# One contiguous run per partition for every DRAM transfer of a hybrid decoder layer

**Trace summary.** How to read it: one execution, slowest core, us unless ns; L and a number is a source line. 1 busy time by engine, 2 the same in 40 slices (tenths; PEclk the granted TensorE clock), 3 DMA queues, 4 the chain that set the end, 5 groups by cost and what they waited for, 6 DMA issues and landing times.

```text
span 1358.5 us, 22593 instructions; the slowest of 8 cores (1339.9 to 1358.5 us)
## 1 busy us (share of the span) xinstructions
PE 1204.6 (89%) x8657; PEld 835.1 (61%) x8657; DVE 752.3 (55%) x999; ACT 736.3 (54%) x1051; POOL 71.7 (5%) x82
## 2 busy tenths in 40 slices
PE   2779789999999978967979998889999999999996
PEld 0223344444443433535768887768888888888885
DVE  2689698999899778677555565313131313313131
ACT  2666567777777657478657767414233332423332
POOL 1001000000000000011101010100000000000000
PEclk9789899999998989989989999989999999999998
DMA  8475939433652144047966979890110101011000
GB/s 210 148 99 110 137 76 142 75 43 75 126 98 34 15 79 61 18 87 146 156 137 107 175 119 168 124 152 17 47 64 1 63 1 63 18 46 63 1 32 32
DMA packets 87947, 114.30 MB, mean 84 GB/s; under 512 B 2337, under 2 KB 68257, under 8 KB 86818
## 3 DMA queue, kind: packets, MB, share of 16 engines
q0 software_dynamic: 51296, 62.66, 32.8%
q1 hardware_dynamic: 36546, 50.20, 11.9%
HBM read 133.56 MB, written 33.55 MB: 123 GB/s over the span
## 4 chain that ended last, share of the span: by engine, by line
PE 58%; ACT 14%; DVE 10%; DMA 9%; issue 8%; SPq 1%; ACTq 0%; DVEq 0%; POOLq 0%
ACT mem L957 12%; PE pmem L931 11%; PE pmem L913 10%; PE pmem L916 10%; PE pmem L551 7%; DMA mem<-xsT 5%; PE pmem L545 4%; DMA mem<-w_down 3%; PE pmem L664 3%; DVE mem L1353 3%; DVE mem L1361 3%; PE pmem L825 2%; PE pmem L574 2%; PE pmem L572 2%; PE pmem L514 2%
## 5 line engine op out<-in xcount | busy, mean ns | idle before, releaser
L957 ACT ACTIVATE mem<-pmem 128x512 f32<-128x512 f32 (+7 forms) x322 | 250.7, 801 | 433.0 <-PE pmem L916 194.2
L1361 DVE SCALAR_TENSOR_TENSOR mem<-mem 128x512 f32<-128x512 f32 (+4 forms) x472 | 315.8, 737 | 146.3 <-ACT mem L957 139.8
L957 ACT ACTIVATE mem<-mem 128x512 f32<-128x512 f32 (+7 forms) x342 | 291.7, 893 | 49.9 <-DMA mem<-xsT 18.8
L1353 DVE TENSOR_TENSOR mem<-mem 128x1024 f32<-128x1024 f32 (+5 forms) x94 | 151.3, 1624 | 106.1 <-ACT mem L957 89.3
L1353 DVE TENSOR_TENSOR mem<-mem,pmem 128x512 bf16<-128x512 f32 (+1 forms) x96 | 69.6, 731 | 252.2 <-ACT mem L957 242.2
L913 PE MATMUL pmem<-mem 128*128 128x256 bf16 x1408 | 182.5, 273 | 0.0
L916 PE MATMUL pmem<-mem 128*128 128x256 bf16 x1408 | 182.5, 273 | 0.0
L551 PE MATMUL pmem<-mem 128*128 128x512 bf16 x640 | 161.1, 410 | 14.7 <-DVE mem L1353 14.7
L931 PE MATMUL pmem<-mem 128*128 128x256 bf16 x1408 | 159.2, 276 | 6.1 <-DMA mem<-w_down 6.1
L931 PEld LDWEIGHTS pmem<-mem 128*128 128x128 bf16 x1408 | 139.2, 99 | 23.8 <-issue 6.4
L957 ACT ACT_TABLE_LOAD x83 | 106.5, 1283 | 80.1 <-PE pmem L574 40.1
(11 more groups left out here) (81 smaller groups left out, 868.1 us busy)
## 6 DMA issues: line engine op xcount, KB each, us to landing
h1d<-mem POOLq DMA_DIRECT2D x16, 1024.0 KB, 9.9
mem<-h1d SPq DMA_DIRECT2D x16, 1024.0 KB, 6.2
mem<-xsT POOLq DMA_DIRECT2D x13, 1024.0 KB, 14.3
h1d<-xsT SPq DMA_DIRECT2D x8, 1024.0 KB, 9.7
outT<-mem SPq DMA_DIRECT2D x16, 512.0 KB, 2.8
mem<-xsT SPq DMA_DIRECT2D x6, 1024.0 KB, 15.9
mem<-w_in SPq DMA_DIRECT2D x3, 2048.0 KB, 16.1
mem<-w_gate POOLq DMA_DIRECT2D x8, 704.0 KB, 15.4
```

The lines of the kernel that those rows point to most:

```text
L957: return e.activation(out=out, in_=in_, func=func, **kw)
L1353: return e.tensor_tensor(out=out, in0=a, in1=b, op=op)
L1361: return e.scalar_tensor_tensor(out=out, in0=a, scalar=s, in1=b, op0=op0, op1=op1)
```

**Starting point.**

| | before |
|---|---|
| time, median of 2 runs | 1362.86 us (1359.95 to 1365.77) |
| profiled execution: its time, its span on the slowest core | 1360.17 us, 1358.5 us |
| mean granted TensorE clock, core 1 | 0.956 |
| busy: PE, DVE, ACT, POOL | 1204.6, 752.3, 736.3, 71.7 us |
| DMA packets and bytes | 87947, 114.30 MB; 68257 packets under 2 KB |
| GpSimd's queue: packets, MB, share of the DMA engines' span | 51296, 62.66, 32.8% |
| SyncE's queue: packets, MB, share | 36546, 50.20, 11.9% |
| chain that ended last: PE, ACT, DVE, DMA, issue | 58, 14, 10, 9, 8% |

**Computes.**

```python
def token_mixer(h, w_in, ...):
    z = h @ w_in
    zu, zv, xr, gr = jnp.split(z, [512, 1024, 1536], axis=-1)
    y_g = gmlp_group(zu, zv, ...)        # gelu, layer norm, causal mixing in chunks of 128
    y_r = rglru_group(xr, gr, ...)       # causal conv, gates, linear recurrence over the sequence
    y = jnp.concatenate([rms_norm(y_g, g_out_gmlp), rms_norm(y_r, g_out_lru)], axis=-1)
    return y @ w_out

y = token_mixer(rms_norm(h, n_pre_mix), ...)
h = h + rms_norm(y, n_post_mix)
y = mem_cross_attention(rms_norm(h, n_pre_x), rms_norm(mem, n_mem), w_q, w_kv, w_o)
h = h + rms_norm(y, n_post_x)
y = swiglu(rms_norm(h, n_pre_ffn), w_gate, w_up, w_down)
h = h + rms_norm(y, n_post_ffn)
```

**Patch.** The host lays out every input so that a transfer reads one run per partition: 8 KB for an input tile of 256 positions, whole rows of chunks for the weights. The scratch and the output have the same form, one block of 128 partitions by 8 x 256 per tile of 256 positions. In SBUF a tile of 512 positions now lies as two halves of 256, each with its 8 chunks, so that the matmuls on it (`stat`, `proj2`) take an operand of two runs of 256 elements. The copy of the input into the scratch goes by tiles instead of by chunks. All sizes, types, queues, waits and the order of work are as before.

```diff
-    xsT = din("xsT", [D, SEQ])
-    memT = din("memT", [D, 256])
-    w_in_d = din("w_in", [D, 2048])
...
-    w_gate_d = din("w_gate", [D, DFF])
...
-    w_down_d = din("w_down", [DFF, D])
+    xs_d = din("xs", [SEQ // NF, 128, KC * NF])
+    mem_d = din("memp", [128, KC * 256])
+    w_xr_d = din("w_xr", [2, 128, KC * 256])
+    w_uvg_d = din("w_uvg", [3, 128, KC * 512])
...
+    w_gate_d = din("w_gate", [2, 128, KC * DFF // 2])
...
+    w_down_d = din("w_down", [2, 128, FH * D])
...
-    h1d = nc.dram_tensor("h1d", [D, SEG], F32).ap()
+    out_d = nc.dram_tensor("outp", [NFT, 128, KC * NF], F32, kind="ExternalOutput").ap()
+    h1d = nc.dram_tensor("h1d", [NMT, 128, KC * NM], F32).ap()
...
-        xb = [ar.alloc([KC, NT], BF16) for _ in range(2)]
+        xb = [ar.alloc([2 * KC, NF], BF16) for _ in range(2)]
...
+        def chunk(tile, k):
+
+            return tile.rearrange("p (s k) n -> p s k n", s=2)[:, :, k, :]
+
+        def halves(ap):
+            return ap.rearrange("p (s n) -> p s n", s=2)
...
             for q in range(2):
-                e.dma_start(out=xf[0][:, 4 * q:4 * q + 4, :], in_=colblk(xsT, 0, NT)[:, 4 * q:4 * q + 4, :]).then_inc(l_xf[q], 16)
-            e.dma_start(out=wxs[:, :, 0:256], in_=rows(w_in_d[:, 1024:1280])).then_inc(c_wxs, 16)
-            e.dma_start(out=wxs[:, :, 256:512], in_=rows(w_in_d[:, 1280:1536])).then_inc(c_wx2, 16)
+                e.dma_start(out=flat(xf[0][:, KC * q:KC * q + KC, :]), in_=xs_d[q]).then_inc(l_xf[q], 16)
+            e.dma_start(out=flat(wxs[:, 0:KC, :]), in_=w_xr_d[0]).then_inc(c_wxs, 16)
+            e.dma_start(out=flat(wxs[:, KC:2 * KC, :]), in_=w_xr_d[1]).then_inc(c_wx2, 16)
...
-                e.dma_start(out=h1d[k * 128:(k + 1) * 128, :], in_=xsT[k * 128:(k + 1) * 128, OWN0:SEQ]).then_inc(h1c, 16)
+                e.dma_start(out=h1d[k], in_=xs_d[OWN0 // NF + k]).then_inc(h1c, 16)
...
-                e.dma_start(out=xb[t % 2], in_=colblk(xsT, t, NT)).then_inc(l_x[t % 2], 16)
+                e.dma_start(out=xb[t % 2].rearrange("p (s k) n -> p s (k n)", s=2),
+                            in_=xs_d[2 * t:2 * t + 2].rearrange("s p c -> p s c")).then_inc(l_x[t % 2], 16)
...
-                e.dma_start(out=colblk(h1d, n, NM), in_=yw[n % 3], accum_op=ALU.add).then_inc(h1s[n % 3], 16)
+                e.dma_start(out=h1d[n], in_=flat(yw[n % 3]), accum_op=ALU.add).then_inc(h1s[n % 3], 16)
...
-                    e.dma_start(out=wd[:, FH:FC, :], in_=rows(w_down_d[FH * 128:DFF, :])).then_inc(f_w[5], 16)
+                    e.dma_start(out=flat(wd[:, FH:FC, :]), in_=w_down_d[1]).then_inc(f_w[5], 16)
...
-                group(6, NT, [(ones1024, sq[:, k, :]) for k in range(KC)]).then_inc(l_st, 1)
+                for k in range(KC):
+                    ins = e.matmul(halves(ps[6]), lhsT=ones1024, rhs=chunk(sq, k), start=(k == 0), stop=(k == KC - 1))
+                ins.then_inc(l_st, 1)
...
-                        ins = e.matmul(p[:, j * NT:(j + 1) * NT], lhsT=w_[:, k, c * 128:(c + 1) * 128],
-                                       rhs=xb[t % 2][:, k, :], start=(k == 0), stop=(k == KC - 1))
+                        ins = e.matmul(halves(p[:, j * NT:(j + 1) * NT]), lhsT=w_[:, k, c * 128:(c + 1) * 128],
+                                       rhs=chunk(xb[t % 2], k), start=(k == 0), stop=(k == KC - 1))
```

More of the change, by code:

```diff
@@ L69, in din @@
         return nc.dram_tensor(name, shape, F32, kind="ExternalInput").ap()
-    xsT = din("xsT", [D, SEQ])
-    memT = din("memT", [D, 256])
-    w_in_d = din("w_in", [D, 2048])
[L73 to L76, removed]
-    w_gate_d = din("w_gate", [D, DFF])
-    w_up_d = din("w_up", [D, DFF])
-    w_down_d = din("w_down", [DFF, D])
+    xs_d = din("xs", [SEQ // NF, 128, KC * NF])
+    mem_d = din("memp", [128, KC * 256])
+    w_xr_d = din("w_xr", [2, 128, KC * 256])
+    w_uvg_d = din("w_uvg", [3, 128, KC * 512])
+    w_out_d = din("w_out", [128, KC * D])
+    w_q_d = din("w_q", [128, KC * D])
+    w_kv_d = din("w_kv", [2, 128, KC * D])
+    w_o_d = din("w_o", [128, KC * D])
+    w_gate_d = din("w_gate", [2, 128, KC * DFF // 2])
+    w_up_d = din("w_up", [2, 128, KC * DFF // 2])
+    w_down_d = din("w_down", [2, 128, FH * D])
     vecs_d = din("vecs", [128, NV])
@@ L89, in build_program @@
     tmask_d = din("tmask", [128, N_PRE])
-    outT = nc.dram_tensor("outT", [D, SEG], F32, kind="ExternalOutput").ap()
-    h1d = nc.dram_tensor("h1d", [D, SEG], F32).ap()
+    out_d = nc.dram_tensor("outp", [NFT, 128, KC * NF], F32, kind="ExternalOutput").ap()
+    h1d = nc.dram_tensor("h1d", [NMT, 128, KC * NM], F32).ap()
     with ExitStack() as st:
@@ L175, in build_program @@
         w_u, w_v = ar.at(wo_off, [KC, 512], BF16), ar.at(wo_off + 8192, [KC, 512], BF16)
-        wxs = ar.at(F_BASE, [KC, 512], F32)
+        wxs = ar.at(F_BASE, [2 * KC, 256], F32)
         browf, blo = ar.at(F_BASE + 16384, [D], F32), ar.at(F_BASE + 20480, [D], BF16)
@@ L183, in build_program @@
         ar.off = A_BASE
-        xb = [ar.alloc([KC, NT], BF16) for _ in range(2)]
+        xb = [ar.alloc([2 * KC, NF], BF16) for _ in range(2)]
         thr = [ar.alloc([4, NT], F32) for _ in range(2)]
         sq_off = ar.off
-        sq = ar.alloc([KC, NT], BF16)
+        sq = ar.alloc([2 * KC, NF], BF16)
         osq = ar.at(sq_off, [KC, NM], BF16)
@@ L204, in build_program @@
         yb = [ar.at(aw_off + 12288 + 1024 * r, [512], BF16) for r in range(2)]
-        xf = [ar.at(aw_off + 16384, [KC, NT], F32), ar.at(yg_off, [KC, NT], F32), ar.at(wo_off, [KC, NT], F32)]
+        xf = [ar.at(aw_off + 16384, [2 * KC, NF], F32), ar.at(yg_off, [2 * KC, NF], F32), ar.at(wo_off, [2 * KC, NF], F32)]
         gg = [ar.at(aw_off + 24576, [4, NT], F32), ar.at(aw_end, [4, NT], F32)]
@@ L356, in sync_prog @@
             for q in range(2):
-                e.dma_start(out=xf[0][:, 4 * q:4 * q + 4, :], in_=colblk(xsT, 0, NT)[:, 4 * q:4 * q + 4, :]).then_inc(l_xf[q], 16)
-            e.dma_start(out=wxs[:, :, 0:256], in_=rows(w_in_d[:, 1024:1280])).then_inc(c_wxs, 16)
-            e.dma_start(out=wxs[:, :, 256:512], in_=rows(w_in_d[:, 1280:1536])).then_inc(c_wx2, 16)
+                e.dma_start(out=flat(xf[0][:, KC * q:KC * q + KC, :]), in_=xs_d[q]).then_inc(l_xf[q], 16)
+            e.dma_start(out=flat(wxs[:, 0:KC, :]), in_=w_xr_d[0]).then_inc(c_wxs, 16)
+            e.dma_start(out=flat(wxs[:, KC:2 * KC, :]), in_=w_xr_d[1]).then_inc(c_wx2, 16)
             e.dma_start(out=browf[0:1, :], in_=brow_d).then_inc(c_brow, 16)
             for q in range(2):
-                e.dma_start(out=xf[1][:, 4 * q:4 * q + 4, :], in_=colblk(xsT, 1, NT)[:, 4 * q:4 * q + 4, :]).then_inc(l_xf[2 + q], 16)
+                e.dma_start(out=flat(xf[1][:, KC * q:KC * q + KC, :]), in_=xs_d[2 + q]).then_inc(l_xf[2 + q], 16)
             for q in range(2):
-                e.dma_start(out=xf[2][:, 4 * q:4 * q + 4, :], in_=colblk(xsT, 2, NT)[:, 4 * q:4 * q + 4, :]).then_inc(l_xf[4 + q], 16)
+                e.dma_start(out=flat(xf[2][:, KC * q:KC * q + KC, :]), in_=xs_d[4 + q]).then_inc(l_xf[4 + q], 16)
             e.wait_ge(c_blo, 1)
@@ L367, in sync_prog @@
             e.dma_start(out=biasT[32:33, :], in_=blo[0:1, :]).then_inc(c_bld, 16)
-            e.dma_start(out=mt, in_=rows(memT)).then_inc(k_x, 16)
+            e.dma_start(out=flat(mt), in_=mem_d).then_inc(k_x, 16)
             e.wait_ge(l_xc, 4)
-            e.dma_start(out=wus, in_=rows(w_in_d[:, 0:512])).then_inc(c_wus, 16)
+            e.dma_start(out=flat(wus), in_=w_uvg_d[0]).then_inc(c_wus, 16)
             e.dma_start(out=wsf, in_=wsT_d).then_inc(c_wst, 16)
@@ L376, in sync_prog @@
             e.wait_ge(c_fu, KC)
-            e.dma_start(out=wus, in_=rows(w_in_d[:, 512:1024])).then_inc(c_wvs, 16)
+            e.dma_start(out=flat(wus), in_=w_uvg_d[1]).then_inc(c_wvs, 16)
             def h1_copy(k, t):
                 e.wait_ge(l_h, t)
-                e.dma_start(out=h1d[k * 128:(k + 1) * 128, :], in_=xsT[k * 128:(k + 1) * 128, OWN0:SEQ]).then_inc(h1c, 16)
+                e.dma_start(out=h1d[k], in_=xs_d[OWN0 // NF + k]).then_inc(h1c, 16)
             for k in range(5):
@@ L386, in sync_prog @@
             e.wait_ge(l_u, lpos[("K", 3, 0)] + 1)
-            e.dma_start(out=wgs, in_=rows(w_in_d[:, 1536:2048])).then_inc(c_wgs, 16)
+            e.dma_start(out=flat(wgs), in_=w_uvg_d[2]).then_inc(c_wgs, 16)
             for k in range(5, KC):
@@ L398, in sync_prog @@
                 e.wait_ge(h1s[i % 3], 16 * (i // 3 + 1))
-                e.dma_start(out=xa[i % 3], in_=colblk(h1d, i, NM)).then_inc(a_x[i % 3], 16)
+                e.dma_start(out=flat(xa[i % 3]), in_=h1d[i]).then_inc(a_x[i % 3], 16)
             for i in range(2):
@@ L402, in sync_prog @@
                 e.wait_ge(h2s[i], 16)
-                e.dma_start(out=h2t[i], in_=colblk(h1d, i, NF)).then_inc(f_x[i], 16)
+                e.dma_start(out=flat(h2t[i]), in_=h1d[i]).then_inc(f_x[i], 16)
             for t in range(NFT):
@@ L406, in sync_prog @@
```

(64 more changed lines are left out.)

**Effect.** Faster: a run takes 0.87% less time than it did.

The changed kernel took 1348.34 us (median of 16 runs) against 1360.15 us before (15 runs): a ratio of 0.9913, 95% interval 0.9889 to 0.9937, about 12 us faster. The profiled execution took 1347.42 us, its slowest core 1345.9 us.

The account below looks back on a forecast made before the run. It took the kernel to be bound by its engines for most of its length, with three stretches waiting on transfers. Terms of 12 + 12 + 6 = 30 us, less 5, gave 25 us: likeliest 1338 us, between 1318 and 1358 us.

Parts of the forecast that it names:

- That it gets faster, and where: Whole kernel: only three stretches where the chain of waits runs through a transfer give time back; 0.42 for over 2% faster.
- the start: Kernel start: SyncE's queue stands 8.52 us issuing a weight, second input tile lands in 15.43 us; about half back, 12 us.
- the later tiles: Next input tiles: VectorE stood still 14.8 us for them; at the faster landing rate nearly all goes, 12 us.
- the load of w_down: Load of w_down: TensorE's 6.1 us wait for it goes entirely, counted as 6 us.
- 5 off: From 120 to 180 us VectorE is busy 47.4 of 60 us, so part returns as other waits; 5 us deducted.
- The reason given: Input tile loads: 2 KB runs land at 72 KB/us, a weight's 4 KB runs at 131; the tiles should reach the latter.
- The rival, a dearer matmul on two runs of 256: Projection matmul: two runs cost a tenth of 161.1 us, as much again behind it; about 1392 us; slower had chance 0.06.

**Why the prediction was right in direction and too large in size.**

**The main cause.** The kernel is faster because its input tiles and first weight no longer lie in 2 KB and 1 KB runs at pitches of 32 KB and 8 KB (the pitch is the distance from one partition's run to the next partition's). Three kernels on one chip show it: with these runs put back at 32 KB and 8 KB the kernel took 1366.2 us, as before the change (1366.8 us); with the same runs at 36 KB and 12 KB it took 1348.5 us, as the changed kernel (1348.5 us). Neither the length of the runs by itself nor the number of packets set the time: 39819 packets did as well as 18571. Nor did the pitch by itself: with 8 KB runs of the input tiles at 32 KB the kernel took 1348.6 us on a chip where the kernel before took 1368.1 us. What the weight's part in it is was not taken apart.

**That it gets faster, and where: held.** The prediction put the gain into the start and the early input tiles, as places where the chain of waits runs through a transfer. VectorE's recurrence runs once per tile of 512 positions, so its starts, taken at the median of the cores, are a clock of progress: that of tile 0 starts 5.4 us earlier, that of tile 3 12.3 us, and the lead stays at 12.4 us at tile 11. The sum had 12 us for the start, 12 for the later tiles, 6 for the load of w_down and 5 off, 25 us; measured were 5.4 us, 6.9 us (new waits included) and nothing. The 13 us too many lie in the start and in w_down, and the time is in the stated range because that reached 20 us to each side. Putting only the start's old layout back took 1354.3 us, putting only that of the later tiles back 1353.5 us, putting everything else back 1349.3 us, against 1347.8 us for the changed kernel.

**The reason given: failed.** The step was that a 1024 KB tile with 2 KB runs lands at 72 KB/us and a 1536 KB weight with 4 KB runs at 131 KB/us, and that the difference is the length of the run. The two differed in something else as well: the weight's runs follow each other without a gap, the tile's lay 32 KB apart. With 2 KB runs at 36 KB the tile landed in 10.4 us, at 32 KB in 13.0 us, and with 8 KB runs in 9.4 us (medians over the cores, on one chip). The weights whose rows had followed each other gained little or nothing: w_q 11.7 us before and 12.9 us after, w_o 11.8 and 11.9 us, and w_out, at 24.7 and 22.8 us, little.

The Trainium skill bears on both halves. "DMA: Bandwidth & Descriptors", section "Specifications", gives 512 B as the least transfer for line rate; the runs agree, as with 1 KB and 2 KB runs at padded pitches the kernel took 1348.5 us and with such runs packed close 1349.6 us, against 1348.5 us with 8 KB runs. The same page, section "Latency and other measured facts", tells of copies whose rate falls at row pitches of large powers of two, to about half at 4 MiB, and comes back with 4 KiB of padding; it calls the collision of the partitions' streams in DRAM an inference. The runs here agree in kind, at a much smaller pitch: 4 KB of padding brought 17.7 us (1366.2 to 1348.5 us) at 32 KB. That the streams collide is not shown by them.

**The start, 12 us forecast, 5.4 us measured: mis-sized.** The prediction took half of the 24 us for which, on the slowest core, SyncE's queue stood in the issue of a weight and the second input tile was on its way. On five of the eight cores the chain of waits does not run through these at all, but through the first tile's landing and then through work, as on core 3 of the kernel before:

```profile
2.44 16.02 DMA mem<-xsT
...
18.54 1.92 ACT mem L957
...
20.56 2.30 DVE mem L1353
```

There only the first tile's landing could move the start. VectorE's first squaring starts at 21.4 us before and 16.5 us after (median of the cores), 4.9 us. The stall of the queue cost little: with short runs at padded pitches it stood at 6.6 us and with short runs packed close at 6.7 us, and tile 0 came at 74.5 and 73.8 us, against 73.1 us in the changed kernel without the stall, and 80.1 us with short runs at the old pitches. Fewer pieces did end the stall, as forecast, but it was not what set the start.

**The later tiles, 12 us less 5 us for new waits forecast, 6.9 us measured: held, the size in part by luck.** Of the 14.8 us for which VectorE stood on the slowest core, 11.8 us are for the one late tile; over the cores this wait ranged from 1.4 to 15.9 us, with a median of 10.9 us, and it went nearly to nothing (0.8 us at most). About half of it came back as other waits. On core 5 VectorE stood 15.90 us for the tile before the change, and in the same stretch of the changed kernel it stands 1.55 us for ScalarE and 3.82 us for TensorE:

```profile
164.10 2.29 DVE L1353 TENSOR_TENSOR mem<-mem 128x4096 bf16<-128x4096 bf16 x1 [15.90 <-DMA mem<-xsT]
```

```profile
147.78 2.29 DVE L1365 SCALAR_TENSOR_TENSOR mem<-mem 128x2048 f32<-128x2048 f32 x1 [1.55 <-ACT mem L961]
153.89 1.22 DVE L1357 TENSOR_TENSOR mem<-pmem,mem 128x1024 f32<-128x1024 f32 x1 [3.82 <-PE pmem L555]
```

The step from tile 2 to tile 3 shows the same on every core: in the changed kernel it is 30.5 us (31.1 at most), and before the change it was longer by the core's wait for the tile less 5.5 us (waits of 8.6, 11.8 and 15.9 us, steps of 33.6, 36.8 and 40.9 us), and 30.5 us where the wait was 1.4 us. So about half of the wait was time, and 6.1 of the 6.9 us lie in this one step. The 5 us that the prediction took off for this came from VectorE's busy time in the stretch and not from the waits behind it, so that they fit so closely is luck. The other long load of the chain, 25.76 us from 197.5 us, had nothing to give back: the step from the recurrence of tile 4 to that of tile 5 was 35.3 us before and after.

**w_down, 6 us forecast, none measured: failed.** TensorE waited for it 6.1 us before and 7.1 us after on the slowest core. Its last half landed in 45.7 us with runs of 4 KB and takes as long in one run of 44 KB per partition; in the chain of waits of the changed kernel:

```profile
849.64 46.67 DMA mem<-w_down
896.32 0.24 issue
896.56 11.12 PE pmem L935 x78
```

Its rows were 4 KB long and 4 KB apart, so there was no gap in them to lose. What sets its 46 us was not tested; that it is the bytes is only argued, from the same time with runs eleven times as long.

**The rival, a dearer matmul on two runs of 256: did not come.** The projection's matmuls were busy for 157.3 us after and 161.1 us before. The 1392 us given for it add 32 us to the profiled execution's 1360 us; from the median of 1362.86 us, which the forecast of 1338 us starts from, they would be 1395 us.

**What to carry to other kernels.**

When a strided load is slow, look at the pitch between the rows of neighbouring partitions before the length of the run: compare it with a load of the same run length whose rows follow each other, and try a padded pitch, which is a far smaller change than a new layout. A wait is worth what the other cores and the next chain leave of it, so size it by the median core and by the step it delays, and not by the stall that the slowest core shows: here 5.5 us of each core's wait for the late tile stood for other waits behind it. A clock that ticks once per tile, read on every core, finds 5 us in a kernel of 1350 us better than the total time does: two profiled executions of the changed kernel agreed within 1 us in it.

**What the hardware showed that was not expected.**

- 2 KB runs at a pitch of 32 KB made a tile land in 13.0 us, at 36 KB in 10.4 us (medians over the cores), and 8 KB runs at the same 32 KB cost nothing (the kernel took 1348.6 us): pitch and length act only together. Other pitches were not tried.
- The 512 KB tile of the other head group, in 1 KB runs, shows no such thing in its own landing: 9.8 us at 32 KB and 10.2 us at 36 KB (medians over the cores). Yet with that tile alone in short runs at 32 KB VectorE waited 1.0 to 8.8 us for the 512-position tile issued near it; how is open.
- The DMA engines' share doesn't show it: GpSimd's queue had 30.2% at 32 KB and 31.1% at 36 KB, over spans of 1364.8 and 1346.6 us.
- The loss differs by chip or by where the tensors lie: on one chip the kernel before took 1360.4 us, on two others 1368.1 and 1366.8 us, while kernels whose input tiles had no short runs at 32 KB took 1348 to 1350 us on all three.
- Of the transfers with 1 KB runs at a pitch of 8 KB, those of the scratch and the output gained nothing (accumulation 9.9 and 9.5 us, output 2.8 and 2.6 us); why is open.
